# Earlier roots, a memory-key norm in columns, split pooling and moved modulation rows in a two-block transformer kernel

**Trace summary.** One profiled execution on the slowest core, in us unless ns is written; L12 is line 12 of the kernel. 1 busy time (PEld: TensorE's weight loads), 2 busy tenths in 40 slices (PEclk: granted clock), 3 DMA queues, 4 the chain that ended last, 5 costly groups with the idle time before them and its releaser, 6 DMA issues. The chain is left out here.

```text
span 3428.0 us, 45843 instructions
## 1 busy us (share of the span) xinstructions
PE 3298.7 (96%) x18018; PEld 2915.6 (85%) x18018; DVE 2491.6 (73%) x4638; ACT 1276.7 (37%) x2255; POOL 628.3 (18%) x657
## 2 busy tenths in 40 slices
PE   7989899999999999999999999999999999999998
PEld 6788678887999998978789999989999977888887
DVE  5576677888888897576688889878888964653333
ACT  4475442323332334334433332443332342433232
POOL 0100011112522220301052222133222213000000
PEclk9999899999999999999999999999999999999999
DMA  5201245564233333523113333322333243123332
GB/s 171 62 19 50 74 148 184 163 185 139 67 119 110 116 95 108 149 80 93 59 56 99 120 111 102 104 70 82 112 110 117 93 126 94 39 80 93 99 97 75
DMA packets 381929, 348.89 MB, mean 102 GB/s; under 512 B 17441, under 2 KB 338337, under 8 KB 381201
## 3 DMA queue, kind: packets, MB, share of 16 engines
q1 hardware_dynamic: 337696, 250.74, 24.1%
q0 software_dynamic: 17232, 46.84, 4.6%
q10 hardware_dynamic: 26784, 48.37, 4.5%
HBM read 339.60 MB, written 2.10 MB: 100 GB/s over the span
## 5 line engine op out<-in xcount | busy, mean ns | idle before, releaser
L812 PE MATMUL ps<-Hh,hib 128*128 128x512 f32 (+2 forms) x2672 | 960.5, 359 | 20.2 <-DVE Hl L2439 8.2
L812 PE MATMUL ps<-Hl,hib 128*128 128x512 f32 (+2 forms) x2672 | 950.1, 356 | 0.0
L812 PE MATMUL ps<-Hh,lob 128*128 128x512 f32 (+2 forms) x2672 | 949.5, 355 | 0.0
L1573 ACT ACTIVATE hib<-rawb 128x1024 fp32r<-128x1024 f32 (+2 forms) x589 | 508.1, 872 | 620.3 <-PE ps L812 612.5
L2311 DVE TENSOR_TENSOR lob<-rawb,hib 128x1024 fp32r<-128x1024 f32 (+2 forms) x361 | 436.2, 1213 | 405.6 <-ACT hib L1573 403.5
L812 PEld LDWEIGHTS ps<-Hh,hib 128*128 128x128 f32 x2672 | 510.2, 191 | 84.4 <-DVE Hl L2439 14.0
L812 PEld LDWEIGHTS ps<-Hh,lob 128*128 128x128 f32 x2672 | 510.0, 191 | 53.0
L812 PEld LDWEIGHTS ps<-Hl,hib 128*128 128x128 f32 x2672 | 510.5, 191 | 49.8 <-issue 0.5
L812 PE MATMUL ps<-Gha,hib 128*128 128x512 f32 (+1 forms) x704 | 239.4, 340 | 7.5 <-DVE lob L2311 3.9
L812 PE MATMUL ps<-Gha,lob 128*128 128x512 f32 (+1 forms) x704 | 238.4, 339 | 0.0
L812 PE MATMUL ps<-Gla,hib 128*128 128x512 f32 (+1 forms) x704 | 238.2, 338 | 0.0
(11 more groups left out here) (324 smaller groups left out, 5887.3 us busy)
## 6 DMA issues: line engine op xcount, KB each, us to landing
rawb<-in_ffn_w_in SPq DMA_DIRECT2D x114, 512.0 KB, 3.8
rawb<-in_ffn_w_out SPq DMA_DIRECT2D x76, 512.0 KB, 3.4
rawb<-in_w_in SPq DMA_DIRECT2D x74, 512.0 KB, 3.6
rawb<-in_w_ff SPq DMA_DIRECT2D x64, 512.0 KB, 3.7
rawb<-in_ffn_w_in SPq DMA_DIRECT2D x124, 256.0 KB, 3.3
MRa<-in_w_mod_t ACTq DMA_DIRECT2D x117, 256.0 KB, 3.3
MR<-in_w_mod_t POOLq DMA_DIRECT2D x112, 256.0 KB, 3.4
MRb<-in_w_mod_t ACTq DMA_DIRECT2D x59, 256.0 KB, 3.2
```

Source lines behind the costliest of these rows:

```text
L812: return e.matmul(out, lhsT, rhs, start=start, stop=stop)
L1573: return e.activation(out, src, f, **k)
```

**Old kernel.**

- median of three runs: 3431.71 us (3430.99 to 3431.86)
- profiled execution: 3429.78 us, span 3428.0 us
- TensorE products (PE): 3298.7 us busy, 96%
- weight loads (PEld, beside PE): 2915.6 us, 85%
- VectorE (DVE): 2491.6 us, 73%
- ScalarE (ACT): 1276.7 us, 37%
- GpSimd (POOL): 628.3 us, 18%
- mean granted clock: 0.981

**Computes.**

```python
def memory_cross_attention(h, mem, kv_norm_g, w_mq, w_mkv, q_g, k_g, w_mo):
    q = rms_norm((h @ w_mq).reshape(B, T, MEM_HEADS, MEM_HEAD_DIM), q_g)
    k, v = jnp.split(rms_norm(mem, kv_norm_g) @ w_mkv, 2, axis=-1)
    k = rms_norm(k.reshape(B, M, MEM_HEADS, MEM_HEAD_DIM), k_g)      # 4 heads of 128
    ...
def spatial_gating_unit(u, v, ln_g, ln_b, w_s, b_s):
    v = layer_norm(v, ln_g, ln_b)
    ...
def mod_norm(x, m, i, g):
    return rms_norm_2(x, g) * (1 + m[:, 3 * i + 1, None]) + m[:, 3 * i, None]

def ffn_sublayer(x, m, i, g, w1, w2):
    a, b = jnp.split(mod_norm(x, m, i, g) @ w1, 2, axis=-1)
    return x + HALF_STEP * m[:, 3 * i + 2, None] * ((silu(a) * b) @ w2)

def multiscale_pool_mixer(v, pool_w, pool_scale):     # windows 2, 4, 8, 16
    ...  # mean over a window, minus v, times pool_w, per group of channels

for l in range(DEPTH_2):
    m = (silu(c) @ w_mod[l] + b_mod[l]).reshape(B, N_MOD, D_MODEL)     # modulation rows
    x = ffn_sublayer(x, m, 0, ...); xc = ffn_sublayer(xc, mc, 0, ...)
    # mixer: conv, pooling, neighbourhood attention on mod_norm(x, m, 1, ...)
    x = ffn_sublayer(x, m, 2, ...)
```

**Change tried.** The root of a norm that opens a feed-forward is issued ahead of the third rounding, and the fourth rounding follows the norm directly. ScalarE passes the fence of a layer's first feed-forward one product later, after which it loads two constants. Memory keys are normed with sums in columns, a root of four columns, and diagonals spread by TensorE. Pooling is cut in two steps. Modulation rows: one in every crossed block, fewer per tile in the output part of three blocks. The scaling of the layer norm's four rows is spread over four steps, its GELU moved before two other steps, and one norm's sum a step later.

```diff
-def mods_beside(c, number):
-    return number - 1 if (c.kt, c.cols) == (3, 256) else number
-def mods_within(f):
-    return f < 3
+def mods_beside(name, c, number):
+    if (c.kt, c.cols) == (3, 256):
+        return number - 1 if name[-1] < 3 else 0
+    return number
...
 beside_pairs, layer 0:
-            put(2 + 2 * n, "pooled", n)
-            put(4 + 2 * n, "project", n)
-            put(5 + 2 * n, "projected", n)
+            put(2 + 3 * n, "pooled", n)
+            put(3 + 3 * n, "pooled ends", n)
+            put(5 + 2 * n, "project", n)
+            put(6 + 2 * n, "projected", n)
 beside_pairs, layer 1:
         put(1, "pooled", 1)
+        put(2, "pooled ends", 1)
-            put(1 + 2 * n, "project", n)
-            put(2 + 2 * n, "projected", n)
+            put(1 + 3 * n, "project", n)
+            put(2 + 3 * n, "projected", n)
...
-NORM_OPENING = [(0, 1, 0, 1, 1, 1, 1, 1, 2, 2), (0, 1, 1, 2, 6)]
+NORM_OPENING = [(0, 0, 1, 1, 1, 1, 1, 1, 2, 2), (0, 1, 1, 2, 6)]
 beside_units:
-    at[8].append(("v out", 0))
+    at[8].insert(1, ("v out", 0))
-    for n in range(3):
+    for n in range(6):
         at[9 + n].append(("ln", n))
...
 TensorE, memory keys (was: head_norm, one 128x256 product of ones and squares per head):
+                def sums_():
+                    b, before = take("mkn", pair)
+                    ...
+                        for i in (2 * n, 2 * n + 1):
+                            m = mm(ps[:, b, i:i + 1], HN[:, pair, 128 * i:128 * i + 128], ones[:, 0:1], True, True)
+                def spread():
+                    for q in range(4):
+                        w.wait_ge(*at("mkdiag", pair, q))
+                        m = mm(ps[:, b, 128 * q:128 * q + 128], ones, HN[:, pair, 128 * q:128 * q + 128], True, True)
+                return [sums_, lambda: None, spread]
 ScalarE, memory keys: square and scaled copy per head, then
+                    act(sm[:, j, 0:4], ps[:, bank("mkn", pair), 0:4], ACT.Sqrt, bias=eps[:, 0:1], scale=1.0 / 128)
+                    for q in range(4):
+                        act(HN[:, pair, 128 * q:128 * q + 128], ident, ACT.Copy, scale=sm[:, j, 4 + q:5 + q])
 VectorE, memory keys: reciprocal of four columns, then
+                    e.tensor_tensor(mk, mk, ps[:, bank("mkn", pair), :].rearrange("p (n t) -> p n t", n=2), ALU.mult)
...
 gemm on ScalarE (on VectorE the same with low_halves):
                 if between:
+                    high_halves(reach(rest[0]) - 1)
+                    steps = norm_steps(*between)
+                    steps[0]()
                     high_halves(reach(rest[0]))
-                    steps = norm_steps(*between)
-                    all_steps(steps)
+                    all_steps(steps[1:])
+                    run_later()
+                    high_halves(reach(rest[1]))
                     rest = rest[2:]
-                    run_later()
...
 seven, on ScalarE and VectorE:
-                    if pos == 4 and mods_within(f) and mod["turn"] is not None:
+                    if pos == 4 and mod["turn"] is not None:
...
 end of ffn on ScalarE; past_fence waits for the marks of all four engines:
-                fence((j, l))
+                if j == "a":
+                    mark("act", "fence", (j, l), "act")
+                else:
+                    fence((j, l))
 near_mixers on ScalarE:
                 whole(("v2", l, "c"))
+                past_fence(("a", l))
                 load(N["c2"][:, :], d["c2"][:, 0:C2_MASK], "c2", l)
...
 norm_values on VectorE:
-                elif n == 2:
-                    (reciprocal, then the four rows)
+                elif n >= 2:
+                    i = n - 2
+                    if i == 0:
+                        (reciprocal)
+                    (row i)
 pooled on VectorE is now pooled_sums (clear, copy, window sums) and pooled_ends (means and ends)
```

More of the change, by code:

```diff
@@ L1276, in tensor, with memory_keys @@
             mark("pe", "fence", 1, "pe")
+            def memory_keys(pair):
+                def sums_():
+                    b, before = take("mkn", pair)
+                    freed(before)
+                    for n in range(2):
+                        w.wait_ge(*at("mksq", pair, n))
+                        for i in (2 * n, 2 * n + 1):
+                            m = mm(ps[:, b, i:i + 1], HN[:, pair, 128 * i:128 * i + 128], ones[:, 0:1], True, True)
+                    m.then_inc(*done(("mksum", pair)))
+                    for n in range(2):
+                        give("o", ("mk", pair), (n, "c"))
+                def spread():
+                    b = get("bank", "mkn", pair)
+                    for q in range(4):
+                        w.wait_ge(*at("mkdiag", pair, q))
+                        m = mm(ps[:, b, 128 * q:128 * q + 128], ones, HN[:, pair, 128 * q:128 * q + 128], True, True)
+                    m.then_inc(*done(("mkspread", pair)))
+                    give("mkn", pair)
+                return [sums_, lambda: None, spread]
             in_turn(grouped(norm_steps("x", 1), NORM_BY_8))
@@ L1281, in tensor @@
                 whole(("mk", pair), fm_products, {"c": c_act(0)})
-                for n in range(2):
-                    head_norm(("o", ("mk", pair), (n, "c")), ones)
+                in_turn(memory_keys(pair))
             whole("mv", tm_products, tm_act(c_act(0)))
@@ L1665, in gemm @@
                     if mods and mod["turn"] is not None:
-                        mod_used(mods_beside(c, mod_turns[mod["turn"]][3]))
+                        mod_used(mods_beside(name, c, mod_turns[mod["turn"]][3]))
                     yield
@@ L1777, in fence, with past_fence @@
                 mark("act", "fence", f, "act")
+                past_fence(f)
+            def past_fence(f):
                 for line in ("pe", "act", "dve", "pool"):
@@ L1975, in scalar, with memory_keys, roots, diagonals @@
             fence(1)
+            def memory_keys(pair):
+                def roots():
+                    j, before = get("small", "mk", pair)
+                    if before is not None:
+                        w.wait_ge(*at("small", *before))
+                    w.wait_ge(*at("mksum", pair))
+                    act(sm[:, j, 0:4], ps[:, bank("mkn", pair), 0:4], ACT.Sqrt, bias=eps[:, 0:1],
+                        scale=1.0 / 128).then_inc(*done(("mkroot", pair)))
+                def diagonals():
+                    j = get("small", "mk", pair)[0]
+                    w.wait_ge(*at("mkrecip", pair))
+                    for q in range(4):
+                        act(HN[:, pair, 128 * q:128 * q + 128], ident, ACT.Copy, scale=sm[:, j, 4 + q:5 + q]).then_inc(
+                            *done(("mkdiag", pair, q), *([("small", "mk", pair)] if q == 3 else [])))
+                return [roots, diagonals]
             in_turn(grouped(norm_steps("x", 1), NORM_BY_8))
@@ L1981, in scalar @@
                 for n in range(2):
-                    key = ("o", ("mk", pair), (n, "c"))
-                    head_norm(key, ("full", ("mk", pair), (n, "c")), 128, TC, None)
+                    b = bank("o", ("mk", pair), (n, "c"))
+                    w.wait_ge(*at("full", ("mk", pair), (n, "c")))
+                    act(HN[:, pair, TC * n:TC * n + TC], ps[:, b, 0:TC], ACT.Square).then_inc(*done(("mksq", pair, n)))
+                    act(MK[:, 2 * pair + n, :], ps[:, b, 0:TC], ACT.Copy, scale=p("mem_k_norm_g")).then_inc(
+                        *done(("free", "o", ("mk", pair), (n, "c")), ("mkraw", pair, n)))
+                in_turn(memory_keys(pair))
             whole("mv")
@@ L2370, in gemm @@
                 if between:
+                    low_halves(reach(rest[0]) - 1)
+                    steps = norm_steps(*between)
+                    steps[0]()
                     low_halves(reach(rest[0]))
-                    all_steps(norm_steps(*between))
+                    all_steps(steps[1:])
+                    run_later()
+                    low_halves(reach(rest[1]))
                     rest = rest[2:]
-                    run_later()
                     yield
@@ L2379, in gemm @@
                     if mods and not c.raw and mod["turn"] is not None:
-                        mod_step(mods_beside(c, mod_turns[mod["turn"]][3]))
+                        mod_step(mods_beside(name, c, mod_turns[mod["turn"]][3]))
                     yield
@@ L2683, in norm_values @@
                         e.bn_aggr(lnv[:, i, 0:2], sm[:, j, 0:6]).then_inc(*done(("lnvar", i), ("small", "ln", i)))
-                elif n == 2:
[L2685 to L2690, removed]
+                elif n >= 2:
+                    i = n - 2
+                    if i == 0:
+                        w.wait_ge(*at("lnsd"))
+                        e.reciprocal(lnv[:, :, 3:4], lnv[:, :, 2:3]).then_inc(*done())
+                        own()
+                    e.tensor_scalar(VV[:, i, :], VV[:, i, :], lnv[:, i, 0:1], lnv[:, i, 3:4], ALU.subtract, ALU.mult).then_inc(
```

(40 more changed lines are left out.)

**Effect.** Change in run time: -1.1%.

The changed kernel took 3394.47 us, median of four runs (3392.63 to 3396.2), against 3431.57 us of the kernel before (median of four too, 3430.99 to 3431.86): ratio 0.9894, 95% interval 0.9883 to 0.9906. That is 37 us, where 20 were forecast, and 2.5 us under the lower end of the range. The profiled execution of the changed kernel took 3395.95 us.

What follows compares the result with a forecast made beforehand. TensorE, busy 96% of the span, was taken as the bound, so only its waits could go: 22 to 28 us, two thirds kept as 16 us, plus 4 us of clock, about 20 us, giving 3412 us, range 3397 to 3425 us.

Steps and rivals of the forecast that it cites:

- Only waits can be gained, about 129 us in all, and a fall of the clock where a wait brings one: Whole kernel: matmul work stays nearly the same, so only TensorE's waits, about 129 us, and clock falls they bring can go.
- One or two clock falls may vanish, 4 us: Stretches with the memory keys and the feed-forward's end: clock 0.91 costs 3.6 us of each 40; 4 us more gain.
- 22 to 28 us of waits, of which two thirds stay: 16 us: Sum over the five places: 22 to 28 us of waits at best, some returning elsewhere as VectorE is busy; 16 us kept.
- The openings, 7 to 9 us: Three normalised feed-forwards' starts: rounding the fourth weight tile earlier saves about 6 us, the earlier root 1 to 3 us more.
- The end of the first feed-forwards, 5 us from 3.0 us of waits at each: End of the two first feed-forwards: ScalarE's wait delays the next roundings, 3.0 us in one stretch, presumably the other; about 5 us.
- Memory keys, 3 to 4 us: Memory keys: waits of 2.9 us for squares and 2.2 us for rounding, less about 1 us more work; 3 to 4 us gain.
- Pooling, 4 to 7 us: Pooling: splitting it frees VectorE for the 4.5 us copy wait and 5.3 us at the turned keys; 4 to 7 us gain.
- Modulation rows, 3 us, and as the way to the other side the rows added inside the crossed blocks: Short output parts: perhaps 3 of 5.5 us saved; contrary case, rows in crossed blocks delay VectorE, about 3440 us; slower 0.05.

**Why the prediction was right in direction and too small in size.**

The change made the kernel 37 us faster (3431.6 to 3394.5 us) because TensorE, which is busy 96% of the time, waits less, and because its products run at a higher clock. In the two profiled executions, 33.9 us apart, it waits 17.3 us less (129.3 to 112.0 us idle), and its products take 16.6 us less (3298.7 to 3282.1 us busy): behind many waits TensorE was granted half of its clock, 1.2 instead of 2.4 GHz. In six stretches of 40 to 60 us around such waits the clock read 0.91 to 0.94 before and 0.94 to 1.00 after. That the clock hangs on the waits, and is worth time by itself, was shown on the kernel before: with eleven of its waits filled by products that nobody reads, and nothing else changed, it took 3422.1 us, 9.8 us less, and its clock in the 6 us around the wait for the convolution's copy was 1.00 instead of 0.50.

- *Only waits can be gained, about 129 us in all, and a fall of the clock where a wait brings one.* Right as a mechanism, but it took the clock for a remainder, and the clock was half of the gain.
- *One or two clock falls may vanish, 4 us.* This is the term that failed, by its size: busy time fell by 16.6 us, four times as much. A stretch of 40 us that reads 0.91 was counted for the memory keys and for one feed-forward's end alone. The stretch with the memory keys stayed at 0.92, and its products gave nothing. The products became shorter by 5.4 us at the openings, the second and third above all, by 4.9 us in and behind the short output parts, by 3.6 us at the pooling (0.91 before, 1.00 after, by the stretches 1485 to 1525 and 1470 to 1510 us) and by 2.3 us at the ends of the first feed-forwards. Of these places only the last had been counted.
- *22 to 28 us of waits, of which two thirds stay: 16 us.* Right as a sum: at the places named 27.5 us of waits went, 7.8 us came back in the crossed blocks and some elsewhere, and 17.3 us stayed. That is partly luck, as two terms were off in opposite directions: 9.8 us went in and behind the short output parts, where 3 us were forecast, and 2.0 us at the ends of the first feed-forwards, where 5 us were.
- *The openings, 7 to 9 us.* The late roundings' waits of 2.1 to 2.2 us were read rightly, and 6.1 us of waits went; nothing more shows that would be owed to the earlier root. The clock, 5.4 us here, was left out. With the old order of root and roundings put back the kernel lost 12 us (ratio 0.993 instead of 0.9894); TensorE's waits for roundings rose from 8.5 to 15.8 us, and the clock in these stretches, 0.97 to 1.00 with the new order, read 0.93 to 0.96.
- *The end of the first feed-forwards, 5 us from 3.0 us of waits at each.* With ScalarE's wait put back the kernel lost 5 us, but the reading was wrong and the agreement is luck. Of the 3.0 us in the stretch from 1320 us, 1.4 us were three waits ahead of the place, by 1329 us; one of 1.5 us was behind ScalarE's wait. And in the first of the two layers, layer 0, the waits stayed as long as they were, 1.4 and 1.5 us before and one of 2.9 us after. The norm's sum that was moved a step later seems to work against the gain there: with it back in its old place, together with the memory keys and the layer norm, TensorE waited 1.5 and 0.4 us.
- *Memory keys, 3 to 4 us.* Between the same products of the two traces 3.1 us, all of it waits: the one for the squares fell from 2.9 to 1.9 us, and the one of 2.2 us for the rounding is gone. Right. Put back together with the layer norm's spreading and the moved sum, it cost 6 us; the other two weren't in the sum.
- *Pooling, 4 to 7 us.* Right for the waits: 6.3 us of them went, and about 1 us came back just behind. The clock gave 3.6 us more. Put back alone, the old pooling cost 6 us, with the waits of 4.5 and 5.3 us back to a tenth.
- *Modulation rows, 3 us, and as the way to the other side the rows added inside the crossed blocks.* Too small: put back as they were, they cost 7 us. The feared loss is real, 3.3, 3.4 and 2.8 us in the three feed-forwards, but the short output parts behind them gain 4.7, 5.2 and 4.9 us, where a wait of 1.8 us at the crossed weights had a clock fall behind it twice (at 2142 and 2682 us).

The Trainium skill, "TensorE: Matmul & The Clock Gate", section "Terms", reckons the penalty of a lowered clock as the time at it times the share not granted. An estimate by that page from the mean clocks here is 3428.0 x 0.019 - 3394.1 x 0.012 = 24 us between the two kernels. The traces show 16.6 us of busy time. Of the 24 us 3.9 us lie on TensorE's waits, where no product is slowed (11.5 us before, 7.6 us after); where the rest of the difference lies stays open, and the measurement decides.

What stays open: what decides whether the clock falls behind a wait. Falls differ between executions of kernels that are alike at the place, in the first 100 us (from 40 to 80 us 0.91 before, 0.87 after and 1.00 with the order of the openings put back) and behind the wait of 2.9 us at the end of layer 0's first feed-forward: 1.00 over 40 us in the changed kernel, 0.91 with the modulation rows put back. So the split into wait and clock holds for the two traces, and single parts are known only to some 5 us.

**What to carry to other kernels.**

Where TensorE is the bound, price a wait as its own length plus what the granted clock may take from the products behind it; read the clock in a stretch of a few us there, not in one of 40. Summed over this kernel 17.3 us of waits took 16.6 us of busy time with them, but place by place that ranged from nothing (the memory keys) to nearly the whole gain (the end of layer 0's first feed-forward). Several short waits can be better than a few long ones, even at a larger sum: TensorE waits for the crossed weights 7.5 us in nine parts after, 5.5 us in three before, and yet crossed blocks and short output parts together gain 5.2 us: the two falls of the clock that lay behind the long ones are gone, and none lies behind the short ones. A step that another engine does ahead of its own waits, as the fourth rounding here, can be worth more than its length says: put back, with the root, it cost 12 us.

**What was not expected of the hardware.**

Products that nobody reads made the kernel faster: 9.8 us, by 53 extra products, though some of them outlasted their wait. In the kernel before, a wait of 1.4 us and one of 1.5 us within 4 us, at the end of the first feed-forward, had a fall of the clock behind them (0.91 over the 40 us from 1340 us), while a wait of 2.2 us at 854 us had none (1.00 over the 40 us from 840 us). The length of a wait doesn't settle it here: in the changed kernel a single wait of 2.9 us at 1351 us had no fall behind it (1.00 over the 40 us from 1330 us), and with the modulation rows put back the same wait had one (0.91). In the kernel before, three waits of 1.83 us for crossed weights, at 1263, 2142 and 2682 us, had a fall behind the second and the third (in the 10 us from 1260, 2138 and 2678 us the clock was 1.00, 0.83 and 0.83); with other waits filled, the same three had one behind the first and the second (0.83, 0.83 and 1.00). Behind the filled waits there was none: with the waits of 1.4 and 1.5 us filled the stretch from 1340 us reads:

```profile
1340.00:1380.00 40.00, 40.00 (x218) 33.81 (x217) 34.52 (x55) 20.99 (x31) 2.43 (x5) 1.00 0.45 140
```
